# Two waits in the load queue of a hybrid decoder layer: when V's weights and the later chunks are issued

**Profiler page.** How to read it: one execution, slowest core, us unless ns; L and a number is a source line. 1 busy time by engine, 2 the same in 40 slices (tenths; PEclk the granted TensorE clock), 3 DMA queues, 4 the chain that set the end, 5 groups by cost and what they waited for, 6 DMA issues and landing times.

```text
span 184.2 us, 3528 instructions; the slowest of 8 cores (183.0 to 184.2 us)
## 1 busy us (share of the span) xinstructions
PE 177.2 (96%) x1367; PEld 165.7 (90%) x1367; DVE 122.0 (66%) x358; ACT 61.6 (33%) x140; POOL 9.0 (5%) x28
## 2 busy tenths in 40 slices
PE   7769999999999999999999999999999999999993
PEld 7539999799799999999999999999999999999981
DVE  0272114898142320799999999888888888898853
ACT  2222224285322133633444433332223333323130
POOL 1000000000010273000000000000000000000000
PEclk9999999999999999999999999999999999999999
DMA  4999999999999289999999999998989999400003
GB/s 121 264 319 323 343 331 342 359 327 354 338 324 327 123 294 313 310 345 320 329 350 347 329 349 345 315 338 299 333 326 285 302 295 338 167 0 0 4 0 114
DMA packets 7935, 50.38 MB, mean 274 GB/s; under 512 B 880, under 2 KB 1264, under 8 KB 2160
## 3 DMA queue, kind: packets, MB, share of 16 engines
q1 hardware_dynamic: 7632, 49.82, 81.0%
q10 hardware_dynamic: 288, 0.35, 0.5%
HBM read 49.64 MB, written 0.52 MB: 272 GB/s over the span
## 4 chain that ended last, share of the span: by engine, by line
PE 91%; DMA 5%; DVE 1%; SPq 1%; issue 0%; DVEq 0%
PE bank L498 68%; PE bank L676 17%; DMA head<-x_and_k 5%; PE bank L534 1%; PE bank L580 1%; PE bank L523 1%; DVE xsq L714 1%; PE bank L569 0%; PE bank L689 0%; SPq L298 0%; PE bank L547 0%; PE bank L587 0%; PE bank L625 0%; DVE x_sum L724 0%; PE bank L564 0%
## 5 line engine op out<-in xcount | busy, mean ns | idle before, releaser
L498 PEld LDWEIGHTS bank<-x1g,ring 128*128 128x128 f32 x704 | 81.9, 190 | 1.7
L498 PE MATMUL bank<-x1g,ring 128*128 128x130 f32 x704 | 82.2, 274 | 0.0
L498 PE MATMUL bank<-xg,ring 128*128 128x132 f32 (+2 forms) x272 | 34.3, 283 | 0.0
L498 PEld LDWEIGHTS bank<-xg,ring 128*128 128x128 f32 x272 | 32.4, 190 | 1.6 <-issue 0.8
L881 DVE TENSOR_TENSOR wd_lo<-ring,wd_hi 128x1024 fp32r<-128x1024 f32 x22 | 26.8, 1219 | 3.5 <-ACT wd_hi L464 3.5
L464 ACT ACTIVATE wd_hi<-ring 128x1024 fp32r<-128x1024 f32 x22 | 22.9, 1046 | 0.0
L477 ACT ACTIVATE act_hi<-gated 128x128 fp32r<-128x128 f32 x22 | 6.9, 312 | 36.8 <-DVE gated L890 36.8
L676 PE MATMUL bank<-wd_hi,act_hi 128*128 128x512 f32 x44 | 19.1, 434 | 0.0
L475 ACT ACTIVATE silu_g<-acc_g 128x128 f32<-128x128 f32 x22 | 6.9, 312 | 32.1 <-DVE acc_g L874 32.1
L676 PE MATMUL bank<-wd_lo,act_hi 128*128 128x512 f32 x44 | 17.4, 395 | 0.0
L676 PE MATMUL bank<-wd_hi,act_lo 128*128 128x512 f32 x44 | 17.3, 393 | 0.0
(11 more groups left out here) (118 smaller groups left out, 125.5 us busy)
## 6 DMA issues: line engine op xcount, KB each, us to landing
ring<-weights SPq DMA_DIRECT2D x45, 1024.0 KB, 10.0
head<-x_and_k SPq DMA_DIRECT2D x3, 385.0 KB, 8.1
ring<-v_tile SPq DMA_DIRECT2D x1, 512.0 KB, 10.1
head<-x_and_k_first SPq DMA_DIRECT2D x1, 389.0 KB, 4.7
const_sb<-const SPq DMA_DIRECT2D x1, 256.5 KB, 12.7
out_rows<-prob ACTq DMA_DIRECT2D x1, 256.0 KB, 2.1
out_rows<-prob SPq DMA_DIRECT2D x2, 128.0 KB, 1.8
coef_sb<-coef ACTq DMA_DIRECT2D x1, 86.0 KB, 4.9
```

What stands on the lines that cost most here:

```text
L498: mm = pe.matmul(out, k_weights(k) if in_head else w[:, (t * KT + k) * P:(t * KT + k + 1) * P], rhs(k), start=k == 0, stop=k == KT - 1)
```

**Starting point.**

| what | value |
|---|---|
| time, median of 3 | 186.34 us (186.15 to 186.44) |
| the profiled execution: time, span of its slowest core | 186.01 us, 184.2 us |
| spans of the 8 cores | 183.0 to 184.2 us |
| TensorE busy | 177.2 us (96%) |
| VectorE, ScalarE busy | 122.0 us (66%), 61.6 us (33%) |
| DMA, mean over the span | 274 GB/s |
| chain that ended last | PE 91%, DMA 5% (blocks of x and K) |

**Reference program.**

```python
h = rms_norm(x, attn_norm_w)
proj = h @ w_in                       # q (8x64) | k (2x64) | v (2x64) | b, c, u (512 each)
q = rms_norm(q, q_norm_w);  k = rms_norm(k, k_norm_w)
attn = sliding_window_attention(q, k, v, sinks)        # window 128
conv = b * causal_dwconv3(c * u, conv_mix_w)
mix = concat(rms_norm(attn), rms_norm(conv))
x = x + mix @ w_out
h = rms_norm(x, ffn_norm_w)
g, u = split(causal_dwconv3(h @ w_up, ffn_conv_w))
x = x + (silu(g) * u) @ w_down
```

**Patch.** SyncE's queue gets two waits. V's transfer is issued when the second of the four blocks has landed, and chunk 1, with all that follows it in the queue, when the fourth has landed. Sizes, order and destinations stay as they are.

```diff
             for i in range(1, PAIRS):
                 sp.dma_start(head[:, KT + i * HEAD:KT + (i + 1) * HEAD], head_d[i - 1]).then_inc(head_in[i], 16)
+            sp.wait_ge(head_in[1], 16)
             sp.dma_start(ring[0][:, KT * P:CHUNK], v_tile_d).then_inc(slot_in[0], 16)
+            sp.wait_ge(head_in[PAIRS - 1], 16)
             for n in range(1, len(ORDER)):
                 if n == 2:
                     sp.dma_start(const[:, :], const_d).then_inc(const_in, 16)
```

**After the run.** Change in run time: +0.9%.

| what | before | after |
|---|---|---|
| time, median of 4 | 186.33 us | 188.06 us (187.66 to 188.44) |
| ratio, 95% interval | 1 | 1.009 (1.0065 to 1.0116) |
| profiled execution: time, span of its slowest core | 186.01, 184.2 us | 188.04, 186.2 us |
| spans of the 8 cores | 183.0 to 184.2 us | 182.9 to 186.2 us |

The kernel became 0.9% slower. The slowest core is core 7 in both profiles, so the two can be laid side by side. Lines of the kernel have moved by two (L498 is now L500, L367 is L369).

A forecast was written before the change was run, and what follows sets the result against it. TensorE, almost without a gap from 13.8 us on, was taken to bound the kernel, so an earlier start moves the end: 1.0 us gained less 0.5 given back leaves 0.5, hence 185.8 us, range 185.0 to 187.3.

The forecast's parts named there:

- The gain: Start of the kernel: holding back V and later chunks lands block 4 at 10.2 us, 1.0 us earlier.
- The price: Q tiles: DMA engines run dry about 1 us, chunk 1 lands at 16.5 to 17 us, giving back 0.5 us.
- The other side: Q tiles: chunk 1 lands at 20.2 us, TensorE waits 2.7 us more, 189.0 us; milder 187.0; chance of slower 0.28.
- The clock: K products: follow-up rival, not in the prediction, that granted clock lost in gaps between blocks causes the loss; no chance given.
- V's wait: Before V's product: V issued at about 7.6 us instead of 2.58 lands at about 11.5 to 12.5 us, in time.

**Why the prediction was wrong.**

**The cause of the slowdown.** The prediction was 185.8 us, 0.5 us faster than before; the kernel took 188.06. Chunk 1 (the weights of the first two Q tiles) and everything behind it were held until the fourth block had been seen to land, at 9.3 to 11.0 us. By 11 us core 7 had moved 2.1 of the 2.2 MB that had been issued to it, and a chunk issued at 10.97 us brought full rates only from 13 us on: the DMA engines moved 86 and 82 GB/s in the two microseconds from 11 to 13, where 352 and 311 had been. TensorE then stalled for chunk 1 and again for chunk 2 (the other two Q tiles), which landed at 23.1 instead of 20.3 us, and the core came out of the Q tiles 2.02 us later (28.68 against 26.66), the 2.0 us by which its span grew. With that wait alone and V issued at once the kernel was 0.91% slower, as with both waits (0.90%); with the same wait released about 3 us earlier, by the second block, it was not slower at all (ratio 0.997, 0.994 to 1.000) and no core stalled for a chunk.

**The gain: the mechanism was wrong.** The prediction had block 4 land 1.0 us earlier, because bytes of V and later chunks, 0.6 MB by 11 us, were taken to have gone ahead at its expense. It landed 0.28 us earlier on core 7 (10.98 against 11.26) and 0.25 in the mean of the eight cores (10.15 against 10.40); in two more runs with both waits the mean was about 10.3. With the chunks held and V not, it was 10.74, later than before. From 5 to 10 us after, the engines were busy 0.93 of the time at 245 GB/s with only the blocks and V in flight. Holding back the later transfers hardly let the blocks go faster; what bounds them was not tried.

**The price: right mechanism, wrong size.** The prediction foresaw that the engines run dry for about 1 us (they were slow for two) and that chunk 1 comes late, and let "about half of the gain" be given back, 0.5 us. Measured on core 7: 1.05 us at chunk 1 and 1.25 us at chunk 2, 2.3 us together, for a gain of 0.29. Two things were wrong in that term. Chunk 1 was put at 16.5 to 17 us and landed at 18.0: block 4, on which it waits, came 0.8 us later than the 10.2 assumed, and the transfer took 7.0 us where the sum left it 6.3 to 6.8. And chunk 2 was named but given no price, although a late stream is late for each of its users: by 20 us core 7 was 1.15 MB behind, 3.4 us at the rate it had before, more than either chunk had to spare (1.3 us for chunk 1, which had landed at 16.2 and was needed at about 17.5, and 1.0 us for chunk 2). When the Q tiles were made not to need chunks 1 and 2 at all, the stall reappeared at const (1.13 us) and chunk 3 (1.99 us).

**The other side.** The strongest way to a slower kernel was the right one, chunk 1 too late, priced at 187.0 us for its milder form (chunk 1 takes 8 us) and 189.0 for the median transfer (10 us). That 188.06 lies between is partly luck: chunk 1 took 7.0 us, less than in either form, and over half of the loss came at chunk 2, which neither prices. The trace before pointed to chunk 2 as well: its slack was 21.3 - 20.3 = 1.0 us on core 7 (it landed at 20.3; the four tiles from 19.49 us on took 7.33 us, so the second Q tile ended and the third began near 19.49 + 7.33 / 4 = 21.3), and it was now to be issued some 7 us later.

**What the time takes from the cores.** A sum for one core missed that the cores would drift apart. Chunk 2 landed at 18.8 us on core 2 (19.8 before) and at 22.9 on core 3 (18.8 before). The metric takes the late core, so that core 2's span fell from 183.4 to 182.9 us did not count.

**The clock was not it.** Core 3 showed a granted clock of 0.50, the lower of the two levels, from 9 to 15 us. With five more matmuls ahead of the first block the clock stayed at 0.998 to 1.000 on all cores, and the kernel was still 1.3% slower, with the same stalls.

**V's wait.** It was taken to be harmless. Alone it made the kernel 0.53% slower (0.29 to 0.77%): chunk 1 then follows V directly, V landed at up to 14.6 us (12.4 before, cores 0 to 6), and TensorE waited 1.2 to 1.3 us for it on three cores; on one of them the span grew by 2.0 us. With both waits nothing followed V directly, it landed at 11.2 to 12.6 us and the stall was 0.3 us at most, so the two losses do not add.

**What to carry to other kernels.**

A wait on a landing in front of an issue puts the time from the last byte to the semaphore, and from the issue to the first byte, into the stream; unless other transfers cover it, the engines stand idle for that long and every later user can be late by it. On core 7 the first of these times was 0.35 us (V) and the second some 1.3 us (chunk 1). Before holding a transfer back, work out how many bytes are still queued when the wait is released, and compare the landing of each later transfer, not only the next, with the moment at which it is needed. Here a hold released by block 2 was covered by V and two blocks and cost nothing; one released by block 4 was covered by the last 0.1 MB of V and cost 2 us on core 7.

**What the runs showed of the hardware that was not expected.**

- Fewer transfers in the queue hardly made the first ones land earlier: block 4's mean over the cores was 10.40 us with everything issued at once, 10.15 to about 10.3 in three runs with V and the chunks held, 10.74 with only the chunks held.
- The cores share unevenly once one of them has nothing in flight: from 12 to 16 us core 2 moved 412 GB/s and core 3 213, where both had some 315 before. "HBM Reference" of the Trainium skill (section "Specifications (TRN2)") states that the two cores of a memory domain share its bandwidth, about 358 GB/s each, and that a core alone measures about 425; the rows agree in kind (625 GB/s for the two together, 630 before), but no run here keeps one core silent. That neighbours share is suggested by all seven traces with a wait: in each of them block 2 lands at least 1.0 us later on one core of 0 and 1, of 2 and 3, of 4 and 5 and of 6 and 7 than on the other, and that core ends later.
- The first block landed at very different times, 4.1 to 7.9 us over the cores of these runs, though it is issued at 0.75 us in all of them. Where it came late, TensorE had idled up to 2.9 us after its first matmuls and the clock often fell to 0.50 in the K products that followed; with 15 instead of 10 matmuls ahead it fell on no core.
